# The experts' rows added to the residual by the gathering DMA instead of by VectorE

**Trace summary.** One profiled execution on the slowest core, in us unless ns is written; L12 is line 12 of the kernel. 1 busy time (PEld: TensorE's weight loads), 2 busy tenths in 40 slices (PEclk: granted clock), 3 DMA queues, 4 the chain that ended last, 5 costly groups with the idle time before them and its releaser, 6 DMA issues. The chain is left out here.

```text
span 1987.7 us, 20481 instructions
## 1 busy us (share of the span) xinstructions
PE 1800.1 (91%) x7107; PEld 1165.1 (59%) x7107; DVE 831.8 (42%) x1533; ACT 371.4 (19%) x747; POOL 156.5 (8%) x235
## 2 busy tenths in 40 slices
PE   5789998999799999999999999999999967999990
PEld 1344466455566664788777777777778543444440
DVE  5871235333454442127754434343422241333326
ACT  0512100011332331114420100101000431111112
POOL 2500000000000000004410000000000001100103
PEclk9999999999899999969999999999999987999995
DMA  4460132252200000220022112121126108999977
GB/s 145 173 211 1 58 153 104 87 217 87 104 1 0 0 1 0 64 64 0 0 56 52 44 43 52 42 53 32 42 79 241 54 32 284 358 369 368 370 266 264
DMA packets 142630, 227.23 MB, mean 114 GB/s; under 512 B 10167, under 2 KB 105872, under 8 KB 140401
## 3 DMA queue, kind: packets, MB, share of 16 engines
q1 hardware_dynamic: 133361, 192.96, 28.6%
q0 software_dynamic: 5760, 20.97, 3.1%
q10 hardware_dynamic: 3456, 12.58, 1.6%
HBM read 205.54 MB, written 29.36 MB: 118 GB/s over the span
## 5 line engine op out<-in xcount | busy, mean ns | idle before, releaser
L1474 PE MATMUL psum<-arena 128*128 (+8 forms) x1752 | 318.4, 339 | 31.9 <-DVE arena L1390 8.5
L1474 PEld LDWEIGHTS psum<-arena 128*128 128x128 f32 (+2 forms) x1752 | 243.2, 189 | 103.1 <-issue 67.0
L1474 PE MATMUL psum<-ring,branches 128*128 128x512 f32 x512 | 226.6, 598 | 3.1 <-DVE branches L1412 3.1
L1474 PE MATMUL psum<-normed_parts,ring_parts 128*128 128x512 f32 x512 | 226.0, 441 | 0.1
L1474 PE MATMUL psum<-normed_parts,arena_parts 128*128 128x512 f32 x512 | 200.3, 391 | 0.0
L1474 PE MATMUL psum<-ring_parts 128*128 128x512 f32 x512 | 199.5, 390 | 0.0
L1474 PE MATMUL psum<-normed,ring 128*128 128x512 f32 (+1 forms) x416 | 173.9, 580 | 5.4 <-ACT branches L750 2.2
L1474 PEld LDWEIGHTS psum<-ring,branches 128*128 128x128 f32 x512 | 96.3, 192 | 115.2 <-issue 112.7
L1474 PEld LDWEIGHTS psum<-normed,ring 128*128 128x128 f32 x416 | 79.4, 191 | 99.2 <-issue 91.7
L1474 PE MATMUL psum<-arena,ring 128*128 128x256 f32 (+1 forms) x384 | 118.4, 471 | 12.4 <-DVE arena L949 5.1
L1474 PE MATMUL psum<-branches,arena 128*128 128x512 f32 x256 | 120.1, 591 | 0.0
(11 more groups left out here) (273 smaller groups left out, 1912.4 us busy)
## 6 DMA issues: line engine op xcount, KB each, us to landing
ring<-in_ada_w_dram SPq DMA_DIRECT2D x12, 2048.0 KB, 10.0
ring<-in_moe_w_gate_dram SPq DMA_DIRECT2D x24, 1024.0 KB, 8.6
ring<-in_moe_w_up_dram SPq DMA_DIRECT2D x24, 1024.0 KB, 12.7
arena<-in_moe_w_down_dram SPq DMA_DIRECT2D x24, 1024.0 KB, 11.5
ring<-in_w_in_dram SPq DMA_DIRECT2D x32, 512.0 KB, 3.9
expert_rows<-branches ACTq DMA_DIRECT2D x24, 512.0 KB, 7.3
ring<-in_forward_basis_dram SPq DMA_DIRECT2D x4, 2048.0 KB, 7.7
ring<-in_inverse_basis_dram SPq DMA_DIRECT2D x4, 2048.0 KB, 7.4
```

The source lines that it names most:

```text
L1474: return pe.matmul(dst, lhsT, rhs, start=first, stop=last)
```

**Timings so far.**

| | before |
|---|---|
| median of three runs | 1990.75 us (1989.15 to 1992.32) |
| profiled execution, its own time | 1989.5 us |
| its span | 1987.7 us |
| TensorE busy | 1800.1 us, 91% of the span |
| VectorE busy | 831.8 us, 42% |
| ScalarE busy | 371.4 us, 19% |
| GpSimd busy | 156.5 us, 8% |
| GpSimd's DMA queue (q0) | 20.97 MB, 3.1% of 16 DMA engines' span |

**Computes.**

```python
def hier_moe(h, w_group, b_group, w_expert, b_expert, w_gate, w_up, w_down):
    # top-1 group of 4, top-2 experts in it: two of 16 experts for each token
    ...
    out = jnp.zeros_like(h)
    for gi in range(MOE_GROUPS):
        sl = slice(gi * MOE_PER_GROUP, (gi + 1) * MOE_PER_GROUP)
        a = jnp.einsum('td,edf->tef', h, w_gate[sl])
        u = jnp.einsum('td,edf->tef', h, w_up[sl])
        act = jax.nn.silu(a) * u * weights[:, gi, :, None]
        out = out + jnp.einsum('tef,efd->td', act, w_down[sl])
    return out

def rmsnorm(x, g):
    xf = x.astype(jnp.float32)
    y = xf * lax.rsqrt(jnp.mean(xf * xf, axis=-1, keepdims=True) + NORM_EPS)
    return (y * g.astype(jnp.float32)).astype(x.dtype)

# in reference(), the last layer
f = hier_moe(h_lat, ...)
x = x + gt2 * f.reshape(x.shape)
return rmsnorm(x, final_norm_g)
```

**Modification.** GpSimd's 16 gathers now write to `x1` itself with `compute_op=ALU.add`, so that the DMA adds each fetched row to what SBUF holds. The order is by n first: the first rows of all eight tiles, then the second rows of all eight. Ahead of the second gather of a tile GpSimd waits until the first one has landed. ScalarE waits for both gathers of a tile by their semaphore instead of for VectorE. VectorE's two additions per tile, the buffers `parts` and the semaphore `dve_moe` go.

```diff
-        parts = cut(arena, 0, 4, 2, D)
...
             pool.sem_inc(s["pool_idx"], 1)
-            for i in range(TT):
-                if i >= 4:
-                    pool.wait_ge(s["dve_moe"], i - 3)
-                for n in range(2):
-                    pool.indirect_dma_start(parts[:, i % 4, n, :], None, slots_dram,
-                                            bass.IndirectOffsetOnAxis(slots_i[:, n, i:i + 1], 0)).then_inc(in_parts[i % 4], 16)
+            for n in range(2):
+                for i in range(TT):
+                    if n == 1:
+                        landed = 32 + 16 * (i // 4)
+                        pool.wait_ge(in_parts[i % 4], landed if i % 4 < 2 else pairs * 16 + landed)
+                        pool.sem_inc(s["pool_idx"], 1)
+                    pool.indirect_dma_start(x1[:, i, :], None, slots_dram,
+                                            bass.IndirectOffsetOnAxis(slots_i[:, n, i:i + 1], 0),
+                                            compute_op=ALU.add).then_inc(in_parts[i % 4], 16)
...
             for i in range(TT):
-                act.wait_ge(s["dve_moe"], i + 1)
+                done = 16 * (i // 4 + 3)
+                act.wait_ge(in_parts[i % 4], done if i % 4 < 2 else pairs * 16 + done)
                 sums(act.activation(square2, x1[:, i, :], ACT.Square, accum_out=ssq[:, i:i + 1]))
...
-            def residual(i):
-                done = 32 * (i // 4 + 1)
-                dve.wait_ge(in_parts[i % 4], done if i % 4 < 2 else pairs * 16 + done)
-                step(dve.tensor_tensor(x1[:, i, :], x1[:, i, :], parts[:, i % 4, 0, :], ALU.add))
-                dve.tensor_tensor(x1[:, i, :], x1[:, i, :], parts[:, i % 4, 1, :], ALU.add).then_inc(s["dve_moe"], 1)
-
-            residual(0)
             dve.wait_ge(s["in_res"], 16)
             for i in range(TT):
-                if i + 1 < TT:
-                    residual(i + 1)
                 dve.wait_ge(s["act_ssq2"], TT + i + 1)
```

More of the change, by code:

```diff
@@ L296, in hybrid_flow_backbone @@
             "in_w_out", "in_x1", "pe_out", "dve_x1", "act_ssq2", "act_rt2", "dve_ms2", "dve_x1n", "pe_hT2", "act_hT2",
-            "in_router", "pe_route", "act_route", "dve_route", "pe_au", "act_silu", "dve_moe",
+            "in_router", "pe_route", "act_route", "dve_route", "pe_au", "act_silu",
             "in_tab", "pool_idx", "pe_count", "dve_hot", "pe_table", "dve_table", "pe_x", "act_h", "dve_h",
```

**Outcome.** New time over old: 1.0051, so slower.

The change made the kernel slower: 2002.59 us median of 6 runs (1997.41 to 2008.17) against 1991.35 us median of 6 (1989.15 to 1994.24), so the medians lie 11.2 us apart. The ratio of the two kernels' times is 1.0051 with a 95% interval of 1.0033 to 1.0069, which is 6.6 to 13.7 us. The profiled execution took 1999.38 us, its span is 1997.5 us, and its TensorE clock was granted at 0.956 of full speed on average (0.959 before).

What follows compares the result with a forecast made beforehand. The DMA engines were taken to bound the new tail: adding gathers at 2.96 us and about five stores put the end at 2004 instead of 1987.7, 16 us slower, less 3 us for overlap. Predicted 2003 us, range 1983 to 2013.

Steps and rivals of the forecast that it cites:

- VectorE set the pace before, and its additions leave the path: In the tail, eight tiles took about 4.27 us each; two VectorE additions of 1.15 and 1.22 us per tile go.
- the 16 us that the engines alone would have given back: With about 2 us of a tile left on VectorE and ScalarE, the engines alone would give back some 16 us.
- plain gathers (6 us): If adding gathers cost what plain ones do, the span would end near 1981.5 us, 6 us earlier.
- The DMA engines set the end after the change: In the tail after the change, gathers and stores on the DMA engines, not VectorE, were to set the end.
- An adding gather costs two plain ones, 2.96 us: Each adding gather, priced as two plain ones, one per source: 2.96 us against 1.48, an estimate.
- The sum: Data from 1943.7 us, tile 0 complete at 1970.3, tile 7 at 1997.5, end at 2004 instead of 1987.7: 16 us slower.
- The sign hangs on the price: Adding gather's price decides faster or slower; at 1.5 times the plain price the loss would be 3 us.
- Three microseconds off for overlap of reads and writes: Taken off the 16 us loss because DMA reads and writes overlap: 3 us.
- The second read is the reason: Adding gathers also read 512 KB of residual from SBUF, three streams instead of two; the add is free, the read halves the rate.
- Gathering all first rows first delays the first complete tile: The new order needs eight gathers before the first tile can complete, and stores start only then.
- The strongest counter-case, 1984.5 us if the second read were free: Second read hides behind the write, adding gathers keep 1.48 us, time 1984.5 us; chance of faster 0.30.

**Why the prediction was right in sign and time, and which of its terms were off.**

The change made the kernel 11.2 us slower (2002.59 against 1991.35 us); 2003 us had been forecast. The main cause: a gather that adds to SBUF takes the DMA engines nearly twice as long as one that copies (2.70 against 1.48 us of all 16 engines), and the whole tail then waits for the DMA engines. With the adding gathers replaced by copying ones in the same order and with the same waits, which leaves the residual's sum out, the kernel took 1985.27 us, 17.3 us less than with the change. Counted from the first gather to the end, the tail was 46.1 us before and 55.6 after, and 39.2 with nobody adding: taking VectorE's additions away in the new order won 6.9 us, and the adding gathers lost 16.4.

- **VectorE set the pace before, and its additions leave the path.** Right. Before, tiles followed each other every 4.27 us with VectorE at 8.45 of 10 us. Without anybody adding, ScalarE's squares were 1.88 us apart where the data was there (1967.52, 1969.39 and 1971.27 us), near the 2 us a tile that had been forecast. Of the 16 us that the engines alone would have given back only 6.9 came, as the forecast had said of plain gathers (6 us): even those keep the DMA engines busy.
- **The DMA engines set the end after the change.** Right. They are full from 1945 to 1990 us (share 1.05; a share over 1 means that packets overlap a little), and ScalarE idles 2.2 us before each late tile until its gather lands. When the adding gathers were ordered in two groups of four tiles, so that the first square came 11 us sooner, the tail stayed at 55.7 us against 55.6.
- **An adding gather costs two plain ones, 2.96 us.** Too dear. By the measure that gave 1.48 us for the plain gather (packet time over 16 engines) the adding one took 72.0% of 60 us over 16, 2.70 us, 1.8 times as much, and since packets overlap a little the gathers landed every 2.49 us. The assumed price was about a fifth too high.
- **The sum: data from 1943.7 us, nine gathers to the first complete tile, seven more and five stores to the last, 6.6 us to the end.** With 2.49 in place of 2.96 it gives 1943.7 + 9 x 2.49 = 1966.1, plus 7 x 2.49 and five stores of 1.29 us, 1990.0, plus 6.6, 1996.6 us; the profiled span is 1997.5. The path is right, but two of its pieces missed and offset each other. The first tile was complete at 1969.4 us, 3.3 later than that: already the first gather landed at 1948.5, where the sum has 1946.2. It landed 6.6 us after its issue began, the first plain gather of the kernel before 4.3 us after. From there the last tile took 21.9 us instead of 23.9, as the stores held the last gathers up by 4.5 us, three to four stores and not five.
- **The sign hangs on the price: at 1.5 times the loss would be 3 us.** Right in direction. The forecast's own sum gives 4.6 us at that price, 1.6 with the three off, and breaks even at 1.3 times the plain price (1.4 with the three off). Measured was 1.8.
- **Three microseconds off for overlap of reads and writes.** This term had no row behind it, and with the price as measured it isn't needed. It and the dear price partly offset each other, and the median lies 1.4 us farther from the one before (11.2 us) than the profiled span does (9.8 us), so the closeness of 2003 to 2002.59 us is luck in part.
- **The second read is the reason.** The traces fit, but do not prove it. The full DMA engines deliver 210 GB/s while adding, against 384 while copying in the same order, and up to 419 in a run of copies with stores among them. If the residual is read as well, 2 x 210 = 420 GB/s are read, the same as that top rate. The median 4 KB packet takes 328 ns adding and 159 plain. The Trainium skill, page "Collectives: The Full Stack", section "The bandwidth ceiling: the fold count and why AG ≠ RS ≠ AR", gives the second source read, and not the addition, as the reason why ReduceScatter runs at half the rate of AllGather; the trace agrees with the rate, 210 against 384 GB/s and 328 against 159 ns a packet. The cost goes mostly by bytes, since halving the width at the same number of packets brought the kernel to 1987.0 us and the median packet to 178 ns. That the read and not a slow adder is at fault is not isolated; both would go by bytes.
- **Gathering all first rows first delays the first complete tile.** Right, and not priced by itself. With this order alone (GpSimd's waits with it) and VectorE still adding the kernel took 2002.42 us, a tail 9.9 us longer than before. That equals the loss of the whole change by coincidence and is not a part of it to be added: with VectorE's additions gone the delay is hidden behind DMA work, as adding gathers in two groups of four tiles show, whose tail was no shorter.
- **The strongest counter-case, 1984.5 us if the second read were free.** Its premise is false here, as the adding gather took 2.70 us and not 1.48. Its number was good for gathers at that price: with copies in place of additions the kernel took 1985.27 us.

**What to carry to other kernels.**

Before an addition is moved from an engine into a DMA, add up the DMA time of the stage. Here the plain gathers and the stores took 34 us of all 16 engines in a tail of 46 us, and 54 us once the gathers added (89.6% of 60 us). VectorE was relieved of 16 additions of 1.2 us, and the DMA engines were given as much, 19.5 us, where they had only 12 to spare. And when the engine that consumes the tiles sets the pace, gather what completes the first tile first: all first rows and then all second rows cost 9.9 us of tail with VectorE still adding.

**What the runs showed of the hardware that was not expected.**

- GpSimd spends more on an adding gather: 1.55 us (1.58 the first) against 0.94 us, so that issues are 1.85 us apart instead of 1.24. It was hidden behind 2.49 us of DMA per gather, and became the pace of the issues when the rows were halved.
- Some 70% of the gap between a copying and an adding tail disappeared by halving the bytes alone (55.6 to 43.9 us, where no adding gives 39.2), with as many packets and semaphore waits as before. The tail of copying gathers at half width was not measured.
- Stores on SyncE's queue share the engines with the gathers: their median time to landing rose from 3.2 to 9.1 us, and late tiles came 3.82 us apart, the 2.49 us of an adding gather plus 1.3 us of a store.
